# Reordering the start of each head pair in the attention of a hybrid decoder step

**Profiler page.** The page is one execution under the profiler, slowest core; times in us unless marked ns, Lnnn a source line. Parts: engine busy times, 40 slices in busy tenths (PEclk is TensorE's granted clock), DMA queues, the critical chain, the costliest instruction groups (busy, mean ns, idle before and its releaser), DMA issues.

```text
span 3046.4 us, 42732 instructions
## 1 busy us (share of the span) xinstructions
PE 2810.0 (92%) x16960; PEld 2539.9 (83%) x16960; DVE 1459.7 (48%) x2015; ACT 608.3 (20%) x773; POOL 1517.6 (50%) x1593
## 2 busy tenths in 40 slices
PE   5999999989999999998868999998779999999996
PEld 3888889879999999997855666666559999999996
DVE  3442423364444544444665564655345454454444
ACT  4312030340000000002442322222231001000002
POOL 3433332375555555556445645454125666566554
PEclk9999999999999999999878999999879999999998
DMA  5342424232222222221000000002331111111111
GB/s 211 112 120 98 106 82 120 57 107 90 69 75 70 69 76 83 76 69 45 30 32 14 25 9 23 9 23 59 103 85 42 48 48 48 48 41 48 48 41 65
DMA packets 93753, 199.90 MB, mean 66 GB/s; under 512 B 25210, under 2 KB 52218, under 8 KB 92830
## 3 DMA queue, kind: packets, MB, share of 16 engines
q1 hardware_dynamic: 91026, 196.27, 20.4%
q10 hardware_dynamic: 2640, 2.44, 0.3%
HBM read 188.07 MB, written 10.61 MB: 65 GB/s over the span
## 4 chain that ended last, share of the span: by engine, by line
PE 85%; DVE 6%; ACT 3%; SPq 2%; issue 1%; DMA 1%; POOL 1%; DVEq 0%; POOLq 0%; ACTq 0%
PE ps L635 68%; PE ps L1809 4%; PE ps L1830 3%; PE ps L594 1%; PE ps L1782 1%; PE ps L1761 1%; PE ps L616 1%; SPq L2059 1%; SPq L2058 1%; PE ps L1727 1%; SPq L2061 1%; PE ps L1212 1%; PE ps L1222 1%; PE ps L1203 0%; DMA ada_raw_start<-in_ada_units 0%
## 5 line engine op out<-in xcount | busy, mean ns | idle before, releaser
L555 POOL TENSOR_TENSOR w_hi<-w_raw,ones 128x256 fp32r<-128x256 f32 x684 | 520.2, 793 | 1054.2 <-PE ps L635 944.5
L560 POOL TENSOR_TENSOR w_lo<-w_raw,w_hi 128x256 fp32r<-128x256 f32 x684 | 622.3, 941 | 13.4
L635 PE MATMUL ps<-hn_head_f,w_hi 128*128 128x344 f32 x2112 | 451.1, 322 | 16.1 <-DVE hn_rest_f L800 16.1
L635 PE MATMUL ps<-hn_rest_f,w_hi 128*128 128x344 f32 x2112 | 448.7, 321 | 0.0
L635 PE MATMUL ps<-hn_head_f,w_lo 128*128 128x344 f32 x2112 | 447.5, 320 | 0.0
L635 PEld LDWEIGHTS ps<-hn_head_f,w_hi 128*128 128x128 f32 x2112 | 355.5, 189 | 27.4 <-issue 27.1
L635 PEld LDWEIGHTS ps<-hn_rest_f,w_hi 128*128 128x128 f32 x2112 | 357.1, 189 | 0.0
L635 PEld LDWEIGHTS ps<-hn_head_f,w_lo 128*128 128x128 f32 x2112 | 353.8, 188 | 0.0
L690 DVE SCALAR_TENSOR_TENSOR x<-ps,mod,x 128x688 f32<-128x688 f32 x208 | 194.2, 934 | 311.3 <-PE ps L635 311.3
L635 PE MATMUL ps<-h_head,w_hi 128*128 128x344 f32 x1056 | 225.5, 322 | 7.5 <-DVE h_rest L929 7.5
L635 PE MATMUL ps<-h_head,w_lo 128*128 128x344 f32 x1056 | 225.6, 322 | 0.0
(11 more groups left out here) (416 smaller groups left out, 4455.6 us busy)
## 6 DMA issues: line engine op xcount, KB each, us to landing
w_raw<-in_w_units SPq DMA_DIRECT2D x187, 512.0 KB, 3.5
ada_raw<-in_ada_units SPq DMA_DIRECT2D x96, 512.0 KB, 4.3
ada_raw_start<-in_ada_units SPq DMA_DIRECT2D x16, 512.0 KB, 14.6
x<-in_x SPq DMA_DIRECT2D x8, 516.0 KB, 6.4
row_bcast<-row_scratch SPq DMA_DIRECT2D x4, 1032.0 KB, 6.0
out_y<-y_tiles SPq DMA_DIRECT2D x8, 516.0 KB, 3.0
state_s<-in_state_C SPq DMA_DIRECT2D x4, 1024.0 KB, 7.9
out_C_sample<-state_s SPq DMA_DIRECT2D x4, 1024.0 KB, 10.0
```

Source lines behind the costliest of these rows:

```text
L555: ins = pool.tensor_tensor(hi[s][:, k:k + 2, :], raw[u % 2][:, k:k + 2, :], ones[:, :].unsqueeze(1).to_broadcast([P, 2, P]), ALU.mult)
L560: ins = pool.tensor_tensor(lo[s][:, k:k + 2, :], raw[u % 2][:, k:k + 2, :], hi[s][:, k:k + 2, :].bitcast(F32), ALU.subtract)
L635: mm = nc.tensor.matmul(out(c), w, v[:, a:b], start=(first and p_ == 0), stop=(last and p_ == 2))
```

**Old kernel.**

- time, median of 3 runs: 3050.83 us (3044.96 to 3052.55)
- the profiled execution: 3048.48 us, span 3046.4 us
- TensorE busy: 2810.0 us, 92% of the span
- VectorE busy: 1459.7 us, 48%
- ScalarE busy: 608.3 us, 20%
- GpSimd busy: 1517.6 us, 50%
- granted TensorE clock, mean: 0.959 of full speed
- attention, 1560 to 2115 us: TensorE busy, VectorE busy: 502.55 us, 320.22 us of 555 us
- attention: granted TensorE clock: 0.95

**Task.**

```python
q = (rms_norm(h @ w_dq, g_q) @ w_uq).reshape(bsz, s, 16, 64 + 32)
q_nope, q_pe = q[..., :64], apply_rope(q[..., 64:], pos)
k_nope = jnp.einsum('bkc,chd->bkhd', ckv, w_uk)
v = jnp.einsum('bkc,chd->bkhd', ckv, w_uv)
sc = jnp.einsum('bqhd,bkhd->bhqk', q_nope, k_nope) + jnp.einsum('bqhr,bkr->bhqk', q_pe, kpe)
sc = jnp.where(k_pos[None, :] <= q_pos[:, None], sc * ATT_SCALE, -jnp.inf)
p = jax.nn.softmax(sc, axis=-1)
o = jnp.einsum('bhqk,bkhd->bqhd', p, v)
```

**Change tried.** At the start of a pair, ScalarE now makes both rotated copies before it waits for the keys. VectorE does the normalisation of the previous pair's second head between the rests of the queries and the rests of the keys. The rotation of the samples' queries, which stood behind the rests of the keys, now stands behind the first five fills of the list of maxima, values and outputs.

```diff
@@ ScalarE, act_attention
             for e in range(2):
                 act.wait_ge(rot_sum, 2 * p + e + 1)
                 act.activation(qh[e][ROT[e], :], N["rot"][ROT[e], 0:SEQ], ACT.Copy).then_inc(rot_head, 1)
-                if e == 0:
-                    filled(act, ("keys", p))
+            filled(act, ("keys", p))
+            for e in range(2):
                 act.activation(kh[e][HALF[e], :], ring_slot(("keys", p))[HALF[e]], ACT.Copy).then_inc(k_head, 1)
@@ VectorE, dve_attention
-        def rests(p):
+        def query_rests(p):
             for e in range(2):
                 dve.wait_ge(q_head, 2 * p + e + 1)
...
+
+        def key_rests(p):
             for e in range(2):
                 dve.wait_ge(k_head, 2 * p + e + 1)
...
             if p:
                 row_inverse(2 * p - 1)
             rope(p)
-            rests(p)
-            rope_samples(p)
+            query_rests(p)
             if p:
                 normalize(2 * p - 1)
-            for step in merged_fills(p) + score_fills(p, 0):
+            key_rests(p)
+            for k, step in enumerate(merged_fills(p) + score_fills(p, 0)):
+                if k == 5:
+                    rope_samples(p)
                 evict(step)
```

**Outcome.** New time over old: 0.9895, so faster.

| | before | after |
|---|---|---|
| time, median | 3049.99 us (4 runs, 3044.96 to 3052.55) | 3016.29 us (4 runs, 3016.03 to 3016.95) |
| ratio, 95% interval | | 0.9895 [0.9884, 0.9907] |
| profiled execution, span | 3046.4 us | 3014.1 us |

Before has a fourth run here, made beside the changed kernel. The kernel is 33.7 us faster; the interval of the ratio stands for 28 to 35 us. By the two profiled executions it is 32.3 us, and against the 22 runs of before that were made beside the experiments (3047.86 us) it is 31.6 us.

What follows compares the result with a forecast made beforehand. At each head pair's start, VectorE was taken to hold TensorE through three slowly freed PSUM slots. Waits of 22 us plus 5 us of clock made 27 us, from 3050.8 to 3024 us; range 3010 to 3040 in 8 of 10 cases.

Steps and rivals of the forecast that it cites:

- shorter waits of TensorE: Seams of all eight pairs: TensorE waits less for VectorE, seven seams at 3.0 us and one at 1 us, 22 us.
- a higher clock behind them: Behind the idle seam: a shorter gap may avoid the low clock in two of four seams without output fills, 5 us.
- the first maximum would start 3.4 us earlier: VectorE in the seam: 0.9 us from the key heads, 1.4 from the normalisation, 1.1 from the samples' rotation.
- Seams with output fills: TensorE's 2.26 us wait for VectorE's first addition goes, with 0.9 us at the keys' slot: 3.2 us.
- the samples' rotation at 1.1 us: VectorE's rotation ahead of the first maximum, 1.1 us, goes behind five fills, where VectorE waits for TensorE anyway.
- The first pair: The first pair's seam: nothing to normalise there, so a gain of about 1 us.
- a low stretch: Behind the idle seam: granted clock 0.55 over 6 us; the work would take some 2.7 us less at full clock.
- Nothing was given back: Scores behind the seam: TensorE's own work, so little of the gain was expected to be given back.
- The rival: Rotation holds a slot in every pair, normalisation delays the first key rest, clock falls elsewhere: 3062 us; chance of slower 0.03.

**Why the prediction was right, and what in it was off.**

The prediction was 3024 us, 27 us below before, with a range of 3010 to 3040 us; 3016.3 us were measured. Both of its terms, shorter waits of TensorE and a higher clock behind them, were right in kind and small in size; which pairs the clock would favour it had only in part.

**The main cause is VectorE's two moves, which let it give back the PSUM slots earlier: the normalisation into its wait for the keys, and the samples' rotation behind the first five fills.** The normalisation moved alone made the kernel 14.3 us faster, the samples' rotation moved alone 14.1 us, ScalarE's new order alone 3.3 us: 31.7 us together, beside 33.7 us for all three (31.6 us against the same runs of before). The parts add up; each is known to some 3 or 4 us, so that an interplay of a few us is not excluded.

**Waits of TensorE: forecast 22 us, measured 24.2 us.** With TensorE kept busy by repeated fills, so that the clock stayed full, while VectorE worked in the order of before, the third, fifth and seventh pair took 63.9 us and the fourth and sixth 79.1 us. The changed kernel takes 60.7 and 75.1 us at the same clock. That is 3.2 us three times (in the fifth pair after adding back 1.9 us, which the clock cost it), 4.0 us three times with the eighth, 2.8 us in the second (against the same kernel with repeated fills, at 0.92 and 0.89), and 0.2 us lost in the first. This puts the waits at their price with the full clock. The forecast that the first maximum would start 3.4 us earlier in the third pair held to the row: 12.12 us after the rotation's start where it had been 15.52 us.

**What was mis-sized in it.** Seams with output fills were forecast at 3.2 us and gave 4.0 us. The prediction took the samples' rotation at 1.1 us, from the third pair. In the fourth it took about 2.5 us, as two additions of 8 elements a row waited for GpSimd (1.93 us, against 0.34 us where the changed kernel does them). Its first addition so came 4.86 us earlier against the rotation (12.12 us where it was 16.98 us). The first pair, forecast to gain 1 us, gained nothing: it took 64.42 us where it had taken 64.26 us. Its first maximum on VectorE did start 1.3 us earlier (12.5 us after the rotation's start where it was 13.8 us), but behind the first two maxima TensorE waits for GpSimd to split the values' weights (3.6 us before, 2.4 us after), which the change does not touch: the values began 14.33 us after the rotation's start before and 14.34 us after. The granted clock of the pair was 0.92 where it had been 0.95.

**The clock: forecast 5 us, measured 6.6 us.** Of the 8.6 us that the low clock cost before in the third to the eighth pair, the changed kernel got back all but 1.9 us. The prediction expected this in two pairs out of four with no output fills. It came in the third and the seventh of these, and also in the sixth and eighth, which have output fills and had shown 0.98. In the fifth, the granted clock was still 0.50 over the 5 us behind the wait for the keys' slot. The sum came near by luck in part: a low stretch was priced at 2.7 us, from the third pair, and cost 1.4 us there and 2.1 and 2.2 us in the fifth and the seventh, and 2.9 us of the 6.6 us came from the two pairs that the prediction had not counted. That the idle time in the seam takes the clock down was shown by filling it: with repeated matmuls in the waits, and nothing else changed, the kernel was 9.8 us faster and the granted clock 1.00 in all six pairs. The Trainium skill says the same of the mechanism (TensorE: Matmul & The Clock Gate, "What's actually happening"): the throttled state is the default, and activity releases the full clock. The trace agrees; the two levels, 1.2 and 2.4 GHz, show as 0.50 and 1.00.

**Nothing was given back.** The rival, a slower kernel because the rotation of the samples' queries holds a slot among the maxima, did not come: moved alone it made the kernel 14.1 us faster. Only in the second pair, where the maxima are not mixed with other work, is it a new wait, of 2.9 us ahead of the matmul that turns the maxima into a row, in place of 4.0 us and 0.4 us earlier.

**The rest.** The pairs account for 30.8 of the 32.3 us between the two profiled executions; 24.2 and 6.6 us are the split of these. The other 1.5 us lie outside the attention: the changed kernel came to it 1.4 us later, and from the last inversion to the end it took 914.7 us, against 917.6 us before. The three kernels with one part of the change took 914.5 to 914.9 us there and the one with the repeated fills 916.0 us, though in all of them that stretch is the code of before. So the 2.9 us are most likely how this one execution of before went; its other executions have no profile to show it.

**What to carry to other kernels.**

Read a seam by who frees the buffer that the busy engine waits for, and list what stands ahead of that release on the slower engine: work whose inputs are long there belongs in that engine's own wait, and work that is needed late belongs behind the first releases. Price a wait of TensorE with the clock behind it: here the third to the eighth pair lost 8.6 us to it, and even useless matmuls in the gap made the kernel 9.8 us faster. Take the price of a small instruction from all its instances and not from one, as its longest may be ten times its shortest.

**What the runs showed of the hardware.**

An addition of VectorE with both inputs in SBUF and 8 elements a row took 0.15 us at its shortest and 1.76 us at its longest, in the kernel before. A pair has two of them, and the first was the long one. The timeline of before, cut to the first addition of the fourth pair:

```profile
1774.82 1.75 DVE L2003 TENSOR_TENSOR q_rot_samples<-rot_a_samples,rot_b_samples 32x8 f32<-32x8 f32 x1
```

It started while an instruction of GpSimd ran and ended at 1776.57 us, 0.02 us after it (1776.55 us). So did the first addition of every pair of before. The second one took 0.15 us, so that the row of both ends 0.2 us after GpSimd's instruction: 1776.75 us behind 1776.55 us (before, fourth pair), 1709.99 us behind 1709.78 us (before, third pair), 1711.01 us behind 1710.80 us (ScalarE's order alone), and 1650.83 us behind 1650.63 us (after, second pair). In the other seven pairs of the changed kernel no instruction of GpSimd ran beside them, and both took 0.34 us together. The two products of the same rotation, with one input in PSUM, kept their 0.16 us and 0.17 us beside a running instruction of GpSimd. That the additions wait for it is read from these ends; no run took GpSimd's instruction away alone. The Trainium skill (SBUF — State Buffer, "SBUF: two separate sides") states a rule of that form: a VectorE instruction with two SBUF inputs and a GpSimd instruction that reads SBUF share one pair of ports, and the later one is blocked until the other has ended. These rows agree with it. In the changed kernel it still costs 1.92 us in the second pair, among the maxima.

The granted clock did not follow the length of the gap alone. The third, fifth and seventh pair of the changed kernel run the same instructions, and TensorE's first two waits in the seam are 1.15 and 1.27 us in all three. The third and seventh stayed at 1.00, and the fifth fell. Its busy time by stretch, after (stretch, length, busy time of TensorE, of its weight loads, VectorE, ScalarE and GpSimd, then granted clock, DMA share, GB/s):

```profile
1838.00:1843.00 5.00, 2.57 (x13) 1.72 (x11) 4.19 (x6) 3.10 (x5) 4.76 (x5) 0.89 0.63 199
1843.00:1848.00 5.00, 5.00 (x21) 4.71 (x21) 3.42 (x4) 0.60 (x1) 3.31 (x2) 0.50 0.03 11
1848.00:1853.00 5.00, 4.83 (x38) 4.63 (x37) 3.13 (x10) 0.99 (x2) 0.00 (x0) 0.92 0.00 0
```

TensorE was busy for all of the second stretch, at half the clock, and did 21 matmuls in it, and 38 in 4.83 us of the next. What decides between the three pairs stays open.
